# Expert stages of a two-block transformer kernel: token parts on VectorE, counts ahead of gates, shared products behind the first picks

### Which function is being tuned?

```python
def hierarchical_moe(h, ...):                      # first block
    g_top = jnp.argmax(g_logits, axis=-1)          # 1 of 4 groups
    e_val, e_loc = lax.top_k(e_in, 2)              # 2 of its 8 experts
    e_w = jax.nn.softmax(e_val, axis=-1) * g_w[:, None]
    # each expert: (silu(x @ w_gate[e]) * (x @ w_up[e])) @ w_down[e], weighted and added

def moe_ffn(h, w_router, router_bias, w_gu, w_down, w_sh_gu, w_sh_down):   # second block
    scores = jax.nn.sigmoid((t @ w_router).astype(f32))
    choice = scores + router_bias.astype(f32)
    # 4 of 8 groups, then 8 of their 64 experts by choice; weights from scores, times 2.5
    # shared expert: w_sh_gu (1024 x 512), silu and product, w_sh_down (256 x 1024)
```

### Which lines change?

The token parts of both stages are made on VectorE in the gap between its normalised rows and the router's result: two casts, two subtractions, two casts, two subtractions. ScalarE makes only the last cast, GpSimd none of it. In the first stage VectorE signals the mask before it computes the gates. In the second stage the mask is signalled before gates and shared hidden rows; TensorE does three of the shared expert's four up products, then the counts, then the fourth; the down products stand behind round 0's gate/up products. The load into the slot of the shared down weights is issued behind two down loads. The semaphore `tok3` now counts only the last cast, twice.

```diff
--- before.py
+++ after.py
@@ -155,8 +155,9 @@
 
     sp.wait_ge(ev(m.over[0]), m.over[1])
     load_first_down(sp, m, ev, 1)
-    sp.wait_ge(ev(m.p + "tok3"), 3 * TT)
+    sp.wait_ge(ev(m.p + "tok3"), TT)
     load_first_down(sp, m, ev, 0)
+    moe_sp_first(sp, m, ev, m.before_downs, RING)
     sp.wait_ge(ev(m.p + "order"), 1)
     load_gu_pair(RING + 1)
     for i in range(1, m.NQ):
@@ -194,14 +195,28 @@
                         pair(g, g)
 
 
-def part_out(act, m, ev, part):
+def token_parts(dve, m, ev):
 
     for t in range(TT):
-        if part:
-            act.wait_ge(ev(m.p + "rest"), 2 * part - 1 + t)
-        src = m.rest[t] if part else m.tokens[:, t, :]
-        act.copy(m.tok3[:, part * TT + t, :].rearrange("q (k p) -> q k p", k=KC),
-                 src.rearrange("q (p k) -> q k p", k=KC)).then_inc(ev(m.p + "tok3"), 1)
+        dve.tensor_copy(m.tok3[:, t, :].rearrange("q (k p) -> q k p", k=KC), m.tokens[:, t, :].rearrange("q (p k) -> q k p", k=KC))
+    dve.drain()
+    for t in range(TT):
+        dve.tensor_tensor(m.rest[t].rearrange("q (k p) -> q k p", k=KC), m.tokens[:, t, :].rearrange("q (p k) -> q k p", k=KC),
+                          m.tok3[:, t, :].rearrange("q (k p) -> q k p", k=KC), ALU.subtract)
+    dve.drain()
+    for t in range(TT):
+        dve.tensor_copy(m.tok3[:, TT + t, :], m.rest[t])
+    dve.drain()
+    for t in range(TT):
+        dve.tensor_tensor(m.rest[t], m.rest[t], m.tok3[:, TT + t, :], ALU.subtract)
+    dve.drain().then_inc(ev(m.p + "rest"), 1)
+
+
+def last_part(act, m, ev):
+
+    act.wait_ge(ev(m.p + "rest"), 1)
+    for t in range(TT):
+        act.copy(m.tok3[:, 2 * TT + t, :], m.rest[t]).then_inc(ev(m.p + "tok3"), 1)
 
 
 def moe_pool(pool, m, ev):
@@ -241,13 +256,6 @@
         pool.memset(base2[:, i, :], float(m.R[i]))
         pool.memset(under2[:, i, :], (1 - m.R[i]) / 2 - 0.25 / JOB)
     pool.drain().then_inc(ev(m.p + "ranks"), 1)
-    for part in range(2):
-        for t in range(TT):
-            pool.wait_ge(ev(m.p + "tok3"), 2 * part + t + 1)
-            src = m.rest[t] if part else m.tokens[:, t, :]
-            pool.tensor_tensor(m.rest[t].rearrange("q (p k) -> q p k", k=KC), src.rearrange("q (p k) -> q p k", k=KC),
-                               m.tok3[:, part * TT + t, :].rearrange("q (k p) -> q p k", k=KC), ALU.subtract)
-            pool.drain().then_inc(ev(m.p + "rest"), 1)
 
 
 def moe_act(act, m, ev, ps):
@@ -380,7 +388,7 @@
                                      skip_group_check=True)
         last.then_inc(ev(m.p + "comb"), 1)
 
-    pe.wait_ge(ev(m.p + "tok3"), 3 * TT)
+    pe.wait_ge(ev(m.p + "tok3"), TT)
     pe.wait_ge(ev(m.p + "oneh"), 1)
     slots().then_inc(ev(m.p + "ip"), 1)
     pick(0)
@@ -390,8 +398,6 @@
     pe.matmul(ps[:, BD, 0:m.E], m.numbers[0:m.E, :], m.perm[0:m.E, :], start=True, stop=True)
     pe.matmul(ps[:, BD, m.E:2 * m.E], m.counts[0:m.E, :], m.perm[0:m.E, :], start=True, stop=True).then_inc(
         ev(m.p + "permp"), 1)
-    if shared:
-        shared()
     pe.wait_ge(ev(m.p + "sc0"), 1)
 
     def one(g, gu, down, gu_here=(), down_here=()):
@@ -406,6 +412,8 @@
                                  stop=(k == KC - 1), skip_group_check=True)
         last.then_inc(ev(m.p + "gu"), 1)
         if isinstance(g, int) and g == 0:
+            if shared:
+                shared()
             pe.wait_ge(ev(m.p + "jobs"), 1)
             for i in range(4):
                 last = pe.transpose(ps[0:1, BD + 1, i * JOBS:(i + 1) * JOBS], m.job[0:JOBS, i:i + 1], m.ident[0:JOBS, 0:JOBS])
@@ -670,6 +678,7 @@
             take = carver(DOWNS)
             m.p, m.E, m.NQ = prefix, E, E // PER
             m.over = ("sh_gu", 4) if prefix == "b_" else ("router", 2)
+            m.before_downs = RING - 1 if prefix == "b_" else RING
             m.R = group_rounds
             m.begin = [sum(m.R[:i]) for i in range(m.NQ)]
             m.FIXED = sum(m.R)
@@ -781,6 +790,7 @@
         g8 = m2.lists[:, 128:256].rearrange("p (t g e) -> p t g e", t=TT, g=8)
         g1v = m2.lists[:, 256:336].rearrange("p (t r g) -> p t r g", t=TT, r=5)
         out_tm = hn_tm
+        SH = (2, 3, 7, 0)
 
         def load_gu2(eng, slot, e, sem):
             eng.dma_start(m2.gu_data(slot), A["w_exp_gu_2"][0][bass.ds(e, 1)].rearrange(
@@ -942,7 +952,7 @@
                 sp.dma_start(rw[:, :, 4:36], A["router_ew"][0].rearrange("(k p) n -> p k n", p=P)).then_inc(ev("rw_in"), 16)
                 sp.dma_start(rb[:, 0:4], A["router_gb"].to_broadcast([P, 4])).then_inc(ev("rw_in"), 16)
                 sp.dma_start(rb[:, 4:36], A["router_eb"].to_broadcast([P, 32])).then_inc(ev("rw_in"), 16)
-                moe_sp_first(sp, m1, ev, PER, RING)
+                moe_sp_first(sp, m1, ev, PER, m1.before_downs)
                 moe_sp_first(sp, m1, ev, RING, GU_SLOTS)
                 load_first_down(sp, m1, ev, 2)
                 load_first_down(sp, m1, ev, 3)
@@ -1188,15 +1198,13 @@
 
                 norm(act, "h1_ready", "rstd2")
                 chunks_out(act, "h2_T", "h2T_ready")
-                part_out(act, m1, ev, 0)
+                last_part(act, m1, ev)
                 act.wait_ge(ev("g_shift"), 1)
                 for t in range(TT):
                     act.activation(gr[:, t, :], gl[:, t, :], ACT.Exp, accum_out=stat[:, 16 + t:17 + t])
                 act.drain().then_inc(ev("g_expd"), 1)
-                part_out(act, m1, ev, 1)
                 act.wait_ge(ev("e_shift"), 1)
                 act.activation(er, er, ACT.Exp).then_inc(ev("e_expd"), 1)
-                part_out(act, m1, ev, 2)
                 moe_act(act, m1, ev, ps)
 
                 norm(act, "h3_ready", "rstd3")
@@ -1389,6 +1397,7 @@
                 dve.wait_ge(ev("n2_in"), 16)
                 scale_rows(dve, "rstd2", bc1)
                 dve.drain().then_inc(ev("h2_ready"), 1)
+                token_parts(dve, m1, ev)
 
                 dve.memset(gl[:, :, 4:8], -BIG)
                 dve.memset(gv, FAR)
@@ -1425,7 +1434,7 @@
                     dve.match_replace(er[:, t, :], gv[:, t, :], el[:, t, :], -FAR)
                 dve.drain()
                 dve.tensor_tensor(m1.mask, er, el, ALU.not_equal)
-                dve.drain()
+                dve.drain().then_inc(ev("a_mask"), 1)
                 dve.tensor_tensor(er, el, v8[:, :, 0:1].to_broadcast([P, TT, 32]), ALU.subtract).then_inc(ev("e_shift"), 1)
                 dve.wait_ge(ev("e_expd"), 1)
                 dve.wait_ge(ev("g_expd"), 1)
@@ -1439,7 +1448,7 @@
                 dve.drain()
                 for t in range(TT):
                     dve.tensor_scalar(m1.gate[:, t, :], m1.gate[:, t, :], stat[:, 18 + t:19 + t], None, ALU.mult)
-                dve.drain().then_inc(ev("a_mask"), 1)
+                dve.drain()
                 moe_dve(dve, m1, ev, ps)
                 dve.wait_ge(ev("a_acc"), 1)
                 for t in range(TT):
@@ -1715,7 +1724,7 @@
                 sp.wait_ge(ev("h6_ready"), 1)
                 sp.dma_start(g2row[:], vec(mod[:, 5 * D:6 * D])).then_inc(ev("g2_in"), 16)
                 moe_sp_first(sp, m2, ev, RING, GU_SLOTS)
-                moe_sp_first(sp, m2, ev, 2, RING)
+                moe_sp_first(sp, m2, ev, 2, m2.before_downs)
                 moe_sp(sp, m2, ev)
                 for t in range(TT):
                     for n in range(2):
@@ -1833,16 +1842,13 @@
                 chunks_out(act, "y2_T", "y2T_ready")
                 norm(act, "h5_ready", "rstd6")
                 modulated_out(act, "h6_T", "h6T_ready", S2_SC, S2_SH)
-                act.wait_ge(ev("h6_ready"), 1)
-                part_out(act, m2, ev, 0)
                 for t in range(TT):
                     act.wait_ge(ev("router2"), t + 1)
                     act.activation(scr[:, t, :], ps[:, t, 0:64], ACT.Sigmoid).then_inc(ev("scores"), 1)
-                part_out(act, m2, ev, 1)
+                last_part(act, m2, ev)
                 for k in range(2):
                     act.wait_ge(ev("sh_gu"), k + 1)
-                    act.activation(shs[:, k, :], ps[:, 4 + k, 0:T], ACT.Silu).then_inc(ev("sh_silu"), 1)
-                part_out(act, m2, ev, 2)
+                    act.activation(shs[:, k, :], ps[:, SH[k], 0:T], ACT.Silu).then_inc(ev("sh_silu"), 1)
                 moe_act(act, m2, ev, ps)
 
 
@@ -2052,6 +2058,8 @@
                 for t in range(TT):
                     dve.tensor_tensor(hn_tm[:, t, :], hn_tm[:, t, :], bc2[:, 1, :], ALU.add)
                 dve.drain().then_inc(ev("h6_ready"), 1)
+                dve.wait_ge(ev("h6_T"), 4)
+                token_parts(dve, m2, ev)
 
                 dve.wait_ge(ev("rw2_in"), 32)
                 dve.memset(g1v[:, :, 4, :], FAR)
@@ -2088,7 +2096,7 @@
                     dve.match_replace(chm[:, t, :], gk[:, t, :], cho[:, t, :], -FAR)
                 dve.drain()
                 dve.tensor_tensor(m2.mask, chm, cho, ALU.not_equal)
-                dve.drain()
+                dve.drain().then_inc(ev("b_mask"), 1)
```

(48 more changed lines are left out.)

### What does the profiler show before the change?

One profiled execution on the slowest core, in us unless ns is written; L12 is line 12 of the kernel. 1 busy time (PEld: TensorE's weight loads), 2 busy tenths in 40 slices (PEclk: granted clock), 3 DMA queues, 4 the chain that ended last, 5 costly groups with the idle time before them and its releaser, 6 DMA issues.

```text
span 1450.8 us, 22554 instructions
## 1 busy us (share of the span) xinstructions
PE 1246.7 (86%) x8265; PEld 672.8 (46%) x8265; DVE 523.7 (36%) x1558; ACT 277.8 (19%) x535; POOL 46.1 (3%) x134
## 2 busy tenths in 40 slices
PE   6999977789556667899998898896999999999965
PEld 4763253544222333774444445643544544554532
DVE  0002441343211122499964623441343333334322
ACT  2113321411000032211035403210111111111110
POOL 1001100300000000000000002100000000000000
PEclk9999969589778879899999997898999999999987
DMA  8558921778999859055431442639899999999993
GB/s 292 168 194 297 397 104 22 287 301 340 421 422 421 357 186 340 1 186 177 159 116 58 160 182 90 273 153 426 362 399 390 396 401 398 394 404 396 405 415 139
DMA packets 87567, 400.03 MB, mean 276 GB/s; under 512 B 10944, under 2 KB 19620, under 8 KB 58800
## 3 DMA queue, kind: packets, MB, share of 16 engines
q1 hardware_dynamic: 86272, 398.15, 70.0%
q10 hardware_dynamic: 816, 0.52, 0.2%
q0 software_dynamic: 384, 0.03, 0.0%
HBM read 397.60 MB, written 1.07 MB: 275 GB/s over the span
## 4 chain that ended last, share of the span: by engine, by line
PE 48%; DMA 5%; ACT 2%; DVE 2%; issue 1%; PEld 1%; PEldq 0%; DVEq 0%; ACTq 0%; SPq 0%
PE ps L2122 16%; PE ps L405 13%; PE ps L433 6%; PE ps L369 5%; PE ps L378 3%; DMA big<-in_w_exp_down 2%; DMA ring<-in_w_exp_gu 2%; PE ps L2159 2%; PE ps L359 1%; PE ps L422 1%; ACT big L881 0%; DVE big L1924 0%; DVE big L1922 0%; ACT parts L863 0%; ACT big L1819 0%
## 5 line engine op out<-in xcount | busy, mean ns | idle before, releaser
L405 PE MATMUL ps<-ring,big 128*32 128x512 f32 x2144 | 286.4, 626 | 69.4 <-DMA ring<-in_w_up 45.5
L405 PEld LDWEIGHTS ps<-ring,big 128*32 128x32 f32 x2144 | 82.1, 115 | 235.1 <-issue 234.9
L433 PE MATMUL ps<-big 128*32 128x512 f32 x1216 | 142.5, 610 | 13.5 <-DMA big<-in_w_down 8.6
L2122 PE MATMUL ps<-ring,big 128*128 128x512 f32 x320 | 138.0, 593 | 1.6 <-ACTq L875 1.1
L369 PEld LDWEIGHTS ps<-big 128*128 128x128 bf16 x1920 | 117.7, 100 | 32.8 <-issue 30.2
L369 PE MATMUL ps<-big 128*128 128x128 bf16 x1920 | 127.7, 224 | 1.4 <-ACT big L256 1.4
L405 PE MATMUL ps<-big 128*32 128x512 f32 x288 | 119.6, 619 | 9.4 <-DMA ring<-in_w_exp_gu 9.4
L1910 DVE SCALAR_TENSOR_TENSOR big<-big 128x256 f32<-128x256 f32 x240 | 105.6, 481 | 9.0
L332 DVE TENSOR_TENSOR big<-big,ps 128x256 f32<-128x256 f32 x38 | 16.0, 421 | 234.1 <-ACT big L264 233.9
L2122 PEld LDWEIGHTS ps<-ring,big 128*128 128x128 f32 x320 | 60.6, 190 | 77.2 <-issue 75.1
L264 ACT ACTIVATE big<-ps 128x256 f32<-128x256 f32 x38 | 14.6, 384 | 398.3 <-PE ps L405 398.3
(11 more groups left out here) (448 smaller groups left out, 1291.6 us busy)
## 6 DMA issues: line engine op xcount, KB each, us to landing
ring<-in_w_exp_gu SPq DMA_DIRECT2D x55, 2048.0 KB, 12.8
big<-in_w_exp_down SPq DMA_DIRECT2D x64, 1024.0 KB, 9.2
big<-in_w_down SPq DMA_DIRECT2D x32, 1024.0 KB, 18.3
ring<-in_w_in SPq DMA_DIRECT2D x15, 2048.0 KB, 9.6
ring<-in_w_gate SPq DMA_DIRECT2D x28, 1024.0 KB, 18.2
ring<-in_w_up SPq DMA_DIRECT2D x28, 1024.0 KB, 20.2
ring<-in_w_ada SPq DMA_DIRECT2D x12, 2048.0 KB, 8.9
big<-in_w_exp_gu SPq DMA_DIRECT2D x9, 2048.0 KB, 12.9
```

Of the source, the lines that this page charges most:

```text
L405: last = pe.matmul(ps[rows, BG, :], m.xsT[:, k, rows], m.gu(gu[j], k), start=(k == 0), stop=(k == KC - 1), skip_group_check=True)
L433: last = pe.matmul(ps[rows, BD + n, :], m.hidT[:, k, rows], m.dring[:, down[j], k * D + n * 512:k * D + n * 512 + 512], start=(k == 0), st ...
L2122: last = pe.matmul(bank, lhs(k), rhs(k), start=(k == 0 and start), stop=(k == kk - 1))
```

### How long did it take before?

| | |
|---|---|
| time before, median of 3 (lowest to highest) | 1451.19 us (1450.0 to 1454.01) |
| profiled execution: its time, its span | 1452.81 us, 1450.8 us |
| TensorE busy | 1246.7 us, 86% of the span |
| VectorE busy | 523.7 us, 36% |
| ScalarE busy | 277.8 us, 19% |
| GpSimd busy | 46.1 us, 3% |
| mean granted TensorE clock | 0.916 |
| HBM read | 397.60 MB, 275 GB/s over the span |
| DMA engines busy, 254 to 272, 272 to 290, 290 to 326 us | 0.99, 0.43, 0.73 |
| DMA engines busy, 897 to 914, 914 to 932, 932 to 975 us | 0.95, 0.54, 0.40 to 0.42 |
| DMA engines busy, 975 to 1021, 1021 to 1376, 1376 to 1426 us | 1.01, 0.97, 0.96 |

### What was predicted before the run?

Each expert stage was taken as a serial chain (router product, VectorE routing, counts, picks, first gate/up products) with weight loads behind it. Savings of 5.8 + 3.6 + 2.6 = 12 us gave 1439 us, range 1432 to 1446.

### Did it help?

New time over old: 0.9878, so faster.

| | before | changed |
|---|---|---|
| median (lowest to highest) | 1452.6 us (1450.0 to 1457.24, 4 runs) | 1435.38 us (1422.77 to 1441.96, 4 runs) |
| profiled span | 1450.8 us | 1431.4 us |
| TensorE busy | 1246.7 us | 1236.1 us |
| mean granted clock | 0.916 | 0.926 |

The ratio of the two kernels is 0.9878, with a 95% interval of 0.9843 to 0.9914: 17 us less. The same changed kernel, timed again beside another set of runs, gave 1432.87 us against 1452.04, a ratio of 0.9875 (0.9860 to 0.9891).

The account below looks back on a forecast made before the run.

Parts of the forecast that it names:

- Loads follow the chain: Both expert stages: weight loads wait for slots the serial chain frees, so loads behind it move with it; no separate size.
- The cost of the new VectorE passes: First stage: eight passes over 1024 columns take 9 to 10 us while VectorE idles before the router's result, nearly free.
- The strongest case for a slower kernel: VectorE's strided passes cost about 2.5 us each, 20 in all, delaying first-stage counts; about 1454 us; slower given 0.04.
- The idle time of the first stage: TensorE's wait between zeroing products and counts goes because the mask is signalled ahead of the gates: 5.8 us.
- The second stage: Counts after three shared products, first expert products near 929 instead of 940.1, shared down products (7.1 us) later: net 3.6 us.
- The clock: Closing TensorE's idle gaps may hold the granted clock up around the first gate/up products: 2.6 us over both stages.

### Why was the prediction right, and which of its terms were off?

**The outcome.** 1439 us with a range of 1432 to 1446 was forecast; 1435.38 was measured, 17 us less than before where 12 were forecast. The cause is that the serial chain around the first expert products became 11.2 us shorter in each of the two expert stages, and all loads and rounds behind it moved with it. In the first stage the main cause is that VectorE makes the token parts in an idle stretch, where ScalarE and GpSimd made them beside the gates: with them doing it again, and all else as in the changed kernel, the stretch is 9.6 us longer. In the second it is the order of the shared expert's products: with them ahead of the counts again the stretch is 9.2 us longer. Of the 22.5 us of both stages, 8.7 are idle time of TensorE and 13.7 the same matmuls done in less busy time at a higher granted clock.

**Loads follow the chain: right.** The prediction took it that loads resume when round 1's gate/up products end, so that a gain there lasts to the end. In the second stage that point came at 943.3 us instead of 964.3, and the part behind it took 488.1 us against 486.5, of which TensorE stood idle for 40.3 and 39.6. In eight traces, of the two kernels and their variants, this part took 486.1 to 490.0 us and the part between the two stages 590.3 to 594.1, whatever the stretches took. The chain that ended last still runs through four transfers of weights, of 13.27, 20.20, 9.89 and 22.96 us (13.18, 21.91, 10.31 and 22.13 before). These are the transfers' lengths on that chain and not, as the text on the profile before has it, waits of TensorE: its longest waits for weights there were 9.36 and 9.74 us, before 11.05 and 9.37.

**The cost of the new VectorE passes: right.** Forecast were 9 to 10 us inside an idle stretch; they ran from 256.30 to 266.27, 10.0 us, and the router's last product ended 1.3 us later. The sum came out although the passes are unlike: the four pairs took 2.11, 3.97, 1.29 and 2.36 us, where 2.48 was taken for each, so part of this is luck. The strongest case for a slower kernel, 2.5 us a pass, did not come. In the second stage, which the prediction did not price, the passes ended at 897.4, 4.2 us behind the router product, but the mask was there at 902.6, and the counts behind three shared products began at 904.8, so the delay stayed hidden.

**The idle time of the first stage: right in size, wrong in cause.** The prediction gave 5.8 us to the mask being signalled ahead of the gates. The gap did close (counts follow the zeroing products at once, 5.83 us before). But with the mask late again and all else as in the changed kernel TensorE waited only 1.0 to 1.5 us for it; and with the early mask but the token parts back on ScalarE and GpSimd, the gap moved behind the counts (7.5 us ahead of the one-hot columns), and the stretch was 43.25 us, against 44.85 before and 33.61 in the changed kernel. The step that failed is that TensorE needs only the mask: VectorE computes the gates before positions and one-hot columns in both kernels, so late gates still hold up the picks. What had made the gates late was the making of the token parts: ScalarE's exponential stood behind a cast of two tiles (4.0 us; VectorE waited 2.4 us for it), and a VectorE product of 128x2 numbers took 2.60 us under GpSimd's subtraction, 0.16 without it. So the parts on VectorE are worth 9.6 of the first stage's 11.2 us, on top of the early mask. Without the early mask the stretch was 34.16 and 39.38 us in two traces. The prediction said that GpSimd's passes and ScalarE's other casts leave, and gave that no value.

This is the sort of wait that the Trainium skill describes, page "SBUF — State Buffer", section "Who interferes with whom": a VectorE instruction with two inputs in SBUF contends with a GpSimd instruction that reads SBUF. The trace agrees, with 2.60 us against 0.16 for such an instruction.

**The second stage: right in structure.** Counts behind three shared products, the fourth behind the counts, the down products back after round 0's gate/up products (7.13 us, forecast 7.1): all as said. Net 3.6 us of shortened chain were forecast, 3.06 us of idle time were removed. (By the prediction's own figures, 940.1 less 929 less 7.1, the net is 4.0; and three shared products at the row's pace take 12.0 us, not 12.5.) With the shared products put back ahead of the counts, everything else as in the changed kernel, the stretch grew from 60.86 to 70.04 us and the kernel took 1440.95 us. So the new order is worth 9.2 us of the second stage: 3.4 of idle time and 5.8 of busy time, at a mean granted clock of 0.92 instead of 0.83.

**The clock: right in kind, far too small.** The prediction added 2.6 us over both stages because closed gaps "may" hold the clock up. This is the mis-sized term. In the picks and gate/up products of the first round alone 3.0 us came back in the first stage (5.46 to 4.26, 8.86 to 7.07) and 5.1 in the second (5.46 to 3.05, 9.79 to 7.07), and 13.7 us in the whole of both stretches, of which 1.4 are not the change's (see below). That the gaps cause it, and not the order of work, is shown by the kernel before with useless products put into its gaps: the picks fell from 2.72 to 1.52 us, the gate/up products from 8.86 and 9.79 to 7.07, and the kernel took 1444.63 us against 1452.14. The prediction had the number at hand (9.8 us against 7.05 for the same 64 matmuls) and should have applied it to everything between gap and recovery, in both stages.

The Trainium skill, page "TensorE: Matmul & The Clock Gate", section "What's actually happening", says that the clock has two levels, 1.2 and 2.4 GHz, and that a monitor chooses by how busy the engine has recently been. The traces agree: 0.50 in the picks before (932.1 to 939 us), 1.00 in those of the changed kernel (909.8 to 914 us), and filling the gaps was enough to switch.

**What part is chance.** About 1.4 us of the second stage's gain is not shown to be due to the change: the router product, the same 32 matmuls ahead of all that was moved on TensorE, took 7.09 us before and 5.72 in the changed kernel, but 7.09 and 5.97 in two traces of one and the same other kernel (the changed one with late masks). The granted clock rose earlier in one than in the other. Nor is it explained why the first stage began between 253.5 and 258.6 us in traces with the same instructions ahead of it. That the time fell inside the range is in part luck: 22.5 us off the time before would be 1430, under the lower end of 1432. In the profiled trace 3.1 us of it were lost outside the two stretches, 2.2 of them before the first stage began; in a second trace of the changed kernel, with stretches of the same length, that stage began 2.8 us earlier and the run took 1428.84 us.

### What carries over to other kernels?

Where TensorE waits in a serial stretch, price the gap twice: once for the wait, and once for the work behind it at half clock, here 4 to 5 us behind gaps of 2.4 to 5.8 us. Independent work that has to be done anyway (here one shared product) is worth more inside such a gap than ahead of it, and even useless products in it paid 7.5 us. Where a chain of tiny VectorE instructions decides when TensorE goes on, look first for long GpSimd instructions beside it and for long ScalarE work ahead of its one step in that chain.

### What did the runs show of the hardware that was not expected?

- Short gaps are enough. In the second stage before, TensorE ran at full clock to 928 us, was then busy for 1.65 of 4.2 us (small count products and a wait of 2.58 us), and was granted 0.50 for the next 7 us. With 2.84 us of products in that gap it was granted 1.00 throughout.
- The same kernel can get either clock. The changed kernel with late masks, with 1.46 and with 1.03 us of wait ahead of the counts, took 7.07 us for its gate/up products in the first trace and 9.84 in the second. The longer wait has the faster products, so the length of that wait alone does not decide it; the traces differed before it, with 4.23 and 7.04 us for the router product. One trace of such a kernel does not tell its clock.
- A VectorE instruction of 2 numbers a partition was stretched from 0.16 to 2.60 us by a GpSimd subtraction of 1024 columns beside it: it began 0.28 us after that instruction and ended with it (2.86 us). In the second stage before, a VectorE addition of 16 columns took 2.25 us and a copy of 8 took 2.64 beside such subtractions, 0.19 and 0.17 without them.
